# Two experts instead of four fetched as separate down and up rows at the end of a PEER block

### What does this kernel compute?

```python
h = rmsnorm(x, norm_mix_g[l]); proj = h @ w_in[l]            # conv and attention mixers
...
x = x + mixed @ w_out[l]
x = x + peer_ffn(rmsnorm(x, norm_ffn_g[l]), ...)
return rmsnorm(x, final_norm_g)

# peer_ffn: 8 heads, 16 of 128 x 128 experts for each token and head
v1, i1 = lax.top_k(s1, PEER_TOPK)
v2, i2 = lax.top_k(s2, PEER_TOPK)
...
top_s, pos = lax.top_k(cand, PEER_TOPK)
eidx = jnp.take_along_axis(cidx, pos, axis=-1)
g = jax.nn.softmax(top_s, axis=-1)
u = expert_down[eidx]                                          # rows of 1024 float32
act = jax.nn.gelu(jnp.einsum("chkd,cd->chk", u, xc), approximate=False)
vv = expert_up[eidx]
return jnp.einsum("chk,chkd->cd", g * act, vv)
```

### What does the change do?

The number of experts that are fetched in halves goes from four to two, so gathers 28 and 29 are whole ones. Both down halves (30 and 31) wait for the landing of gather 26, both up halves for the landing of gather 27.

```diff
-LATE = 4
+LATE = 2
...
             for i in range(LATE):
                 wait_home(GATHERS - LATE + i)
-                wait_down(pool, GATHERS - LATE + i - DEPTH)
+                wait_down(pool, GATHERS - LATE - DEPTH)
                 pool.indirect_dma_start(
                     down_of(GATHERS - LATE + i), None, halves,
                     bass.IndirectOffsetOnAxis(ap=late_rows[:, 0, i:i + 1], axis=0)).then_inc(late_down[i], 16)
+            wait_down(pool, GATHERS - LATE - DEPTH + 1)
             for i in range(LATE):
-                wait_down(pool, GATHERS - LATE + i - 1)
                 pool.indirect_dma_start(
                     up_of(GATHERS - LATE + i), None, halves,
                     bass.IndirectOffsetOnAxis(ap=late_rows[:, 1, i:i + 1], axis=0)).then_inc(late_up[i], 16)
```

### What did one profiled run look like?

One profiled execution on the slowest core, in us unless ns is written; L12 is line 12 of the kernel. 1 busy time (PEld: TensorE's weight loads), 2 busy tenths in 40 slices (PEclk: granted clock), 3 DMA queues, 4 the chain that ended last, 5 costly groups with the idle time before them and its releaser, 6 DMA issues.

```text
span 198.0 us, 2107 instructions; the slowest of 8 cores (193.6 to 198.0 us)
## 1 busy us (share of the span) xinstructions
PE 101.5 (51%) x810; PEld 50.4 (25%) x810; DVE 86.5 (44%) x211; ACT 40.1 (20%) x72; POOL 50.8 (26%) x45
## 2 busy tenths in 40 slices
PE   0099999999883847933036000774223332133062
PEld 0079988733430314201013000121001111001011
DVE  1278461003172100981441898874353453428401
ACT  2476262214211302131004003000000000001301
POOL 1004314000000000060524323253443534527400
PEclk9999999999997585665555555555555555555555
DMA  4999999999999999989999999999999999996850
GB/s 104 312 286 351 343 325 344 340 347 329 275 314 360 324 356 330 322 324 280 301 338 361 324 339 344 354 329 351 344 346 341 348 343 341 324 300 238 233 193 26
DMA packets 13170, 61.31 MB, mean 310 GB/s; under 512 B 1604, under 2 KB 1860, under 8 KB 9576
## 3 DMA queue, kind: packets, MB, share of 16 engines
q0 software_dynamic: 5184, 33.56, 50.6%
q1 hardware_dynamic: 7832, 27.60, 42.3%
q10 hardware_dynamic: 144, 0.01, 0.1%
HBM read 61.04 MB, written 0.13 MB: 309 GB/s over the span
## 4 chain that ended last, share of the span: by engine, by line
DMA 71%; PE 19%; issue 4%; POOL 3%; DVE 1%; POOLq 1%; SPq 0%; ACT 0%; DVEq 0%
DMA ring<-in_experts,expert 43%; DMA ring<-in_stream 24%; PE psum L655 4%; DMA ring<-in_experts,late_rows 4%; PE psum L670 3%; PE psum L710 2%; PE psum L712 2%; PE psum L711 2%; PE psum L680 1%; PE psum L678 1%; PE psum L679 1%; POOL ring L321 1%; POOL ring L316 1%; POOLq L62 1%; PE psum L699 1%
## 5 line engine op out<-in xcount | busy, mean ns | idle before, releaser
L655 PE MATMUL psum<-ring,spread 128*32 128x256 f32 x256 | 31.4, 634 | 69.1 <-DVE spread L615 61.6
L306 POOL DMA_INDIRECT ring<-in_experts,expert x28 | 33.2, 1187 | 100.4 <-DVE expert L580 51.5
L608 DVE SCALAR_TENSOR_TENSOR ring<-ring,x_wide 128x1024 f32<-128x1024 f32 x32 | 38.7, 1223 | 32.9 <-DMA ring<-in_experts,expert 32.9
L655 PEld LDWEIGHTS psum<-ring,spread 128*32 128x32 f32 x256 | 9.2, 156 | 90.7 <-DVE spread L615 73.4
L420 ACT ACTIVATE gelu<-dots,stats 128x2 f32<-128x2 f32 x16 | 4.7, 296 | 75.4 <-DVE ring L608 75.4
L655 PE MATMUL psum<-ring,ffn_T 128*32 128x256 f32 x128 | 14.4, 582 | 6.8 <-DMA ring<-in_stream 6.5
L251 POOL TENSOR_TENSOR lo<-ring,hi 128x1024 fp32r<-128x1024 f32 x3 | 7.2, 2395 | 25.1 <-ACT hi L340 25.1
L670 PE MATMUL psum<-h_T,ring 128*128 128x256 f32 x16 | 5.7, 532 | 10.2 <-DMA ring<-in_stream 10.2
L554 DVE MAX8 top<-scores 128x8 f32<-128x128 f32 x4 | 1.0, 285 | 17.9 <-ACT scores L409 17.9
L340 ACT ACTIVATE hi<-ring 128x1024 fp32r<-128x1024 f32 x7 | 7.4, 1057 | 5.2 <-PE psum L680 3.4
L655 PEld LDWEIGHTS psum<-ring,ffn_T 128*32 128x32 f32 x128 | 4.3, 146 | 15.1 <-DMA ring<-in_stream 13.5
(11 more groups left out here) (155 smaller groups left out, 143.9 us busy)
## 6 DMA issues: line engine op xcount, KB each, us to landing
ring<-in_stream SPq DMA_DIRECT2D x48, 512.0 KB, 18.0
x_T<-in_all_T SPq DMA_DIRECT2D x2, 512.0 KB, 6.9
squares_keys<-in_keys SPq DMA_DIRECT2D x2, 512.0 KB, 18.9
ring<-in_experts,expert POOLq DMA_INDIRECT x28, 11.6
x_own<-in_residual SPq DMA_DIRECT2D x1, 128.0 KB, 17.4
ring<-in_experts,late_rows POOLq DMA_INDIRECT x8, 7.7
out_x<-x_att SPq DMA_DIRECT2D x1, 128.0 KB, 1.7
mask<-in_hidden SPq DMA_DIRECT2D x1, 64.0 KB, 11.5
```

The lines of the kernel that those rows point to most:

```text
L306: pool.indirect_dma_start(ring[:, 2 * home(g):2 * home(g) + 2, :].rearrange("p a d -> p (a d)"), None, experts, bass.IndirectOffsetOnAxis( ...
L608: dve.scalar_tensor_tensor(down_of(g), down_of(g), 1.0, x_wide[:, :, :].rearrange("p c n -> p (c n)"), ALU.mult, ALU.mult, accum_out=dots[ ...
L655: done = pe.matmul(target[c * OWN:(c + 1) * OWN, :], left, rows[:, c * QUARTER:(c + 1) * QUARTER], start=start, stop=stop)
```

### What were the times without the change?

| | |
|---|---|
| time, median of 3 runs | 199.67 us (199.24 to 199.75) |
| profiled execution, its own time | 199.81 us |
| its span, slowest core (7) | 198.0 us (all cores 193.6 to 198.0) |
| busy: PE / DVE / ACT / POOL | 51% / 44% / 20% / 26% |
| DMA | 61.31 MB, mean 310 GB/s |
| expert gathers, whole | 28, median 11.6 us from issue to landing |
| half gathers at the end | 8, median 7.7 us from issue to landing |
| chain that ended last, by engine | DMA 71%, PE 19%, issue 4%, POOL 3% |

### What happened to the run time?

New time over old: 0.9962, so close to no change.

The changed kernel took 198.69 us (median of 13 runs, 197.83 to 199.31), against 199.67 us for the kernel before beside it (13 runs). The ratio is 0.9962, with a 95% interval of 0.9944 to 0.998: 0.76 us of 199.67 by the ratio, 0.98 us by the medians. In a second measurement, with new runs of the kernel before beside it, the same kernel stood at 0.997 (0.9938 to 1.0002), an interval that just takes in no change.

A forecast was written before the change was run, and what follows sets the result against it. The prediction took the kernel to be bound by its gathers where the change acts. The last row landing 1.6 us earlier, with some slack lost, gave a gain of 1.5 us: 199.67 - 1.5 = 198.2 us, range 196.9 to 200.0.

The forecast's parts named there:

- The gathers bound the end: Where the change acts, the chain of waits goes from landing to landing; the last full gather, 27, lands at 178.13 us.
- 4.19 MB at 325 GB/s take 12.9 us from the landing of gather 27: Behind gather 27, both halves of experts 28 to 31 remain; the last row lands near 191.0 us.
- The new dependence: Down halves 30 and 31 stand behind two whole gathers; PE begins expert 30 near 189.7, is ready for 31 at 190.8.
- The 2.23 us: At the end, the 16 matmuls of two experts take 2.23 us; the last eight stay behind the landing.
- The hole is worth 2.2 us of transfer, and closing it 1.6 us: Behind gather 27, DMA shares 0.60 and 0.68 in two 3 us stretches miss 2.2 us; last row lands 1.6 us earlier.
- The strongest way to end slower: Last down halves land with up halves near 190.5; sums end at 195.8, time 201.7 us; slower in all had 0.16.

### Why was the prediction right, and where a size was off?

Predicted were 198.2 us (196.9 to 200.0) and faster at 0.66. Measured were 198.69 us and a ratio of 0.9962 (0.9944 to 0.998): faster, inside the range, by half to two thirds of the 1.5 us forecast. In what follows a landing is the moment at which a gather's rows are in SBUF, and the hole is the time behind the landing of gather 27 in which the DMA engines have too little to fetch.

- **The gathers bound the end.** Right. The chains run from landing to landing. The very last link is another one than forecast: on six of the eight cores the changed kernel's chain ends through the last down halves and their dot products, not through the last up half. The two lie close together. With the dot products of the last two experts cut to a quarter the chain went through the last up half again, and the tail behind its landing shrank by only 0.2 us.
- **4.19 MB at 325 GB/s take 12.9 us from the landing of gather 27.** Right. It was 12.0 us on the core that was read (179.27 to 191.29) and 12.8 in the mean of eight.
- **The new dependence: the last down half lands near 187.8 us, weighing ends 1.83 us later, and TensorE is just ready.** Right, but for the last step. It landed at 188.84 and the weighing ended at 190.69, so TensorE still had expert 30 before it when up half 31 landed at 191.29. This cost about 0.2 us in the mean. The 2.23 us that the forecast took for 16 matmuls also held a wait for the last landing; the 16 took 1.98 us.
- **The hole is worth 2.2 us of transfer, and closing it 1.6 us.** This term was mis-sized. The DMA shares of 0.60 and 0.68 were those of the slowest core of one execution, and that core had the largest hole: counted against a share of 0.98 in the six stretches of 2 us behind the landing of gather 27 it was 2.2 us there and 0.4 to 1.3 us on the other seven. The mean of the eight had 0.95, 0.73, 0.80, 0.90, 0.97 and 0.94 in these stretches, which is a hole of about 1.2 us. The last half landed 0.7 us earlier after that landing (13.5 to 12.8 us, means of eight cores), not 1.6; with 0.15 us more of tail behind it, 0.57 us was left.
- **Nothing was counted ahead of the landing of gather 27.** Wrong by omission. With gathers 28 and 29 whole, 1 MB instead of 0.5 is issued at the landings of 24 and 25; the time from landing 24 to 27 fell from 9.48 to 8.88 us and the rate in the 9 us before landing 27 rose from 327 to 346 GB/s (means of eight cores). Every kernel with the earlier issues shows it (8.7 to 9.1 us), with whole rows or halves. That 0.6 us made up a part of what the hole didn't give, so the nearness of the forecast is in part luck.
- **The order of the fetches was given no price.** The forecast let the queue move 325 GB/s in any order. With the same early issues but all down halves first, nothing was gained (ratio 1.0033). The changed kernel keeps the halves of a row together, which the forecast didn't ask for.
- **The strongest way to end slower: landings out of order, 201.7 us.** Didn't occur; down half 31 landed 2.4 us ahead of up half 31.

The main cause of the measured 0.76 us is two things that the change does at once. The last halves are issued 2.3 instead of 7.0 us behind the landing of gather 27, so the DMA engines don't run dry; and the two halves of an expert's row are fetched together (whole rows for 28 and 29, some 3 us apart for 30 and 31). The early issue alone doesn't suffice: with it, but with all down halves ahead of all up halves as in the kernel before, the kernel took 200.63 us against 200.2 (ratio 1.0033). The same kernel with only its row indices changed, so that the halves of a row are fetched one after the other, stood at 0.9971. Whole rows for 28 and 29 don't suffice either where the queue runs dry: with the old waits that kernel took 201.28 us (1.0062). Its last half was issued 8.4 us behind the landing of gather 27, later than in the kernel before, and the halves of 30 and 31 were fetched 7 to 9 us apart. So what the pairing alone is worth at the moments of the kernel before is not shown, and the 0.76 us can't be divided between the two. Fewer and larger transfers as such are not needed for it: eight half transfers at the new moments gave 0.9968, against 0.9962 and 0.997 of the changed kernel. The Trainium skill says otherwise on the face of it: "DMA: Bandwidth & Descriptors", Rules for kernel authors, advises 1 MiB or more in each DMA for the highest bandwidth. With a full queue behind them, halves of 0.5 MB cost nothing that could be told from the interval of 0.9938 to 0.9999.

Open: why the order of the rows counts (nothing in the trace names the mechanism). The halves of a row may be dearer when read apart, or a queue of down rows alone may be slower than a mixed one; the change of the row indices altered both. With all down halves first the rate was lower in the first 6 us behind the landing of gather 27, while down halves landed, and not in the stretch from 8 to 10 us, in which up halves landed (336 GB/s against 322 with the rows paired). That speaks for the slower queue of down rows alone, from one execution of each. Open too is how much of this cost stood in the kernel before, which read the halves apart too and had idle DMA engines besides. The kernel with the old waits lost 1.0 us of mean core span against the kernel before. Its profile shows 0.5 us of it behind the landing of gather 27; no profile of the kernel before exists from that chip to place the rest.

### What carries over to other kernels?

At a tail that is bound by gathers, look at the moment of the last issue and at the DMA share behind the last full transfer; one engine that issues half transfers at 1.2 to 2.1 us each can let the queue run dry. Size such a hole as the mean of all cores, not on the slowest one of a single execution. When halves of rows are fetched, fetch the two of a row back to back: with a full queue the order alone was worth 0.6% of the time here.

### What did the runs show of the hardware?

**The order of addresses in a full queue.** In the first four stretches of 2 us behind the landing of gather 27 the cores moved 312, 308, 282 and 297 GB/s with all down halves ahead of the up halves, and 320, 327, 307 and 291 GB/s with the rows paired (means of eight cores), at a DMA share of 0.98 to 1.00 in both. The busy share doesn't show this cost; the rate does.

**A core that outlasts its neighbour speeds up.** The busy time of the changed kernel in the same stretch, first of core 6 and then of core 7:

```profile
186.00:189.00 3.00, 1.13 (x12) 0.54 (x16) 1.45 (x3) 1.58 (x2) 0.00 (x0) 0.50 0.17 71
```

```profile
186.00:189.00 3.00, 1.43 (x16) 0.59 (x16) 2.52 (x6) 0.29 (x1) 0.00 (x0) 0.50 0.99 378
```

Core 7 moved 330 and 296 GB/s in the two stretches before, while core 6 was still fetching, and 378 once core 6 had all but finished. Core 2 with the down halves first went from 247 to 386 GB/s in the same way when core 3 came to its end, and cores 1 and 4 of the changed kernel moved 396 and 397 GB/s in the stretch shown, with cores 0 and 5 at 29 and 36. This agrees with the Trainium skill, "HBM Reference", Specifications: two cores share one domain, with about 358 GB/s for each when both stream and more for one that streams alone; the 330 and 296 GB/s of core 7 with core 6 at work lie below that share. It also shortens the tail of the slowest core, in which it stands alone; that this shrinks what a change is worth by the slowest core was not tested.
